# Expert stage of a two-block transformer kernel: first weight unit in half loads, modulation quarters a visit sooner, context squares on ScalarE and TensorE, the closing in another order

**Profile.** The page is one execution under the profiler, slowest core; times in us unless marked ns, Lnnn a source line. Parts: engine busy times, 40 slices in busy tenths (PEclk is TensorE's granted clock), DMA queues, the critical chain, the costliest instruction groups (busy, mean ns, idle before and its releaser), DMA issues.

```text
span 2219.4 us, 29248 instructions
## 1 busy us (share of the span) xinstructions
PE 2128.4 (96%) x11957; PEld 1805.3 (81%) x11957; DVE 1354.7 (61%) x1765; ACT 772.0 (35%) x1078; POOL 438.2 (20%) x212
## 2 busy tenths in 40 slices
PE   7987988999999999999999999999999998899998
PEld 7976776888888898758888888888888887679998
DVE  5657878587773258786677772256654236765444
ACT  4343456422222232463322222232222223354443
POOL 0010120122221101252122220112221111143432
PEclk9998989999999999999999999999999999999999
DMA  5227779365653336202456643346654336205664
GB/s 165 95 70 250 254 233 302 88 181 170 189 168 88 94 122 177 76 1 83 129 174 184 180 138 92 103 122 180 185 179 121 92 95 170 76 1 152 178 168 149
DMA packets 415003, 314.93 MB, mean 142 GB/s; under 512 B 27519, under 2 KB 373510, under 8 KB 414870
## 3 DMA queue, kind: packets, MB, share of 16 engines
q1 hardware_dynamic: 375312, 237.43, 36.8%
q10 hardware_dynamic: 39558, 75.64, 10.6%
HBM read 311.97 MB, written 1.05 MB: 141 GB/s over the span
## 4 chain that ended last, share of the span: by engine, by line
PE 83%; DVE 9%; ACT 3%; DMA 1%; issue 1%; POOL 1%; SPq 1%; DVEq 0%; ACTq 0%
PE ps L2060 23%; PE ps L2062 22%; PE ps L2061 22%; DVE w_lo L1194 3%; PE ps L2242 2%; PE ps L2053 2%; ACT w_hi L724 2%; PE ps L2859 1%; PE ps L2821 1%; PE ps L2605 1%; PE ps L2606 1%; PE ps L2607 1%; DVE st L1892 1%; DMA raw<-in_w_in 1%; SPq L693 1%
## 5 line engine op out<-in xcount | busy, mean ns | idle before, releaser
L2060 PE MATMUL ps<-u_hi,w_hi 128*128 128x512 f32 (+2 forms) x2112 | 742.9, 352 | 16.5 <-DVE u_lo L1285 6.4
L2062 PE MATMUL ps<-u_hi,w_lo 128*128 128x512 f32 (+2 forms) x2112 | 731.7, 346 | 0.0
L2061 PE MATMUL ps<-u_lo,w_hi 128*128 128x512 f32 (+2 forms) x2112 | 731.5, 346 | 0.0
L1194 DVE TENSOR_TENSOR w_lo<-raw,w_hi 128x2048 fp32r<-128x2048 f32 (+1 forms) x215 | 452.6, 2107 | 303.4 <-ACT w_hi L724 303.3
L724 ACT CAST w_hi<-raw 128x2048 fp32r<-128x2048 f32 (+1 forms) x215 | 374.6, 1744 | 465.2 <-PE ps L2062 402.2
L2060 PEld LDWEIGHTS ps<-u_hi,w_hi 128*128 128x128 f32 x2112 | 403.1, 191 | 69.1 <-DVE w_lo L1194 9.0
L2062 PEld LDWEIGHTS ps<-u_hi,w_lo 128*128 128x128 f32 x2112 | 403.0, 191 | 48.9
L2061 PEld LDWEIGHTS ps<-u_lo,w_hi 128*128 128x128 f32 x2112 | 403.2, 191 | 46.9
L1974 POOL TENSOR_TENSOR hf_lo<-tmp_b,hf_hi 128x512 fp32r<-128x512 f32 (+1 forms) x88 | 240.7, 2735 | 702.4 <-ACT hf_hi L864 702.4
L1213 DVE SCALAR_TENSOR_TENSOR ada_acc<-ada_w,sc_c,ada_acc 128x512 f32<-128x512 f32 x420 | 319.8, 819 | 7.6 <-DMA ada_w<-in_w_ada 1.7
L2060 PE MATMUL ps<-hf_hi,w_hi 128*128 128x512 f32 (+1 forms) x770 | 270.5, 351 | 0.3 <-POOL hf_lo L1974 0.2
(11 more groups left out here) (402 smaller groups left out, 2167.1 us busy)
## 6 DMA issues: line engine op xcount, KB each, us to landing
ada_w<-in_w_ada ACTq DMA_DIRECT2D x144, 512.0 KB, 4.0
raw<-in_w_ffn_gate SPq DMA_DIRECT2D x88, 512.0 KB, 4.0
raw<-in_w_ffn_up SPq DMA_DIRECT2D x88, 512.0 KB, 5.3
raw<-in_w_in SPq DMA_DIRECT2D x52, 512.0 KB, 4.9
raw<-in_w_ffn_down SPq DMA_DIRECT2D x64, 384.0 KB, 3.4
raw<-in_w_ffn_down SPq DMA_DIRECT2D x64, 320.0 KB, 4.0
raw<-in_w_expert_down SPq DMA_DIRECT2D x26, 512.0 KB, 4.6
raw<-in_w_expert_gate SPq DMA_DIRECT2D x25, 512.0 KB, 4.4
```

What stands on the lines that cost most here:

```text
L1194: tt(low, full, high.bitcast(F32), ALU.subtract).then_inc(lo_done.sem, 1)
L2060: mm(acc, w1, m_hi, start=(first and i == 0), stop=False)
L2061: mm(acc, w1, m_lo, start=False, stop=False)
L2062: ins = mm(acc, w2, m_hi, start=False, stop=(last and i == n - 1))
```

**Starting point.**

| | before |
|---|---|
| time, median of 3 runs (lowest to highest) | 2219.78 us (2217.41 to 2222.10) |
| time of the profiled execution / its span | 2221.2 / 2219.4 us |
| granted TensorE clock, mean of the span | 0.98 |
| TensorE busy | 2128.4 us (96%) |
| VectorE / ScalarE / GpSimd busy | 1354.7 (61%) / 772.0 (35%) / 438.2 us (20%) |
| read from HBM | 311.97 MB, 141 GB/s over the span |

**Task.**

```python
# first block, its end
p_group  = softmax(u @ w_router_group + b)        # 4 groups, one is chosen for a token
p_expert = softmax(u @ w_router_expert + b)       # 4 experts of that group, the two best are kept
y = sum(share[e] * (silu(u @ w_gate[e]) * (u @ w_up[e])) @ w_down[e])
x = rms_norm(h + y, final_norm_w)                 # 256 tokens x 1024
# second block, its start
mod_x = silu(c) @ w_ada[l] + b_ada[l]
h  = h  + 0.5 * g1  * swiglu(modulate(rms_norm(h,  norm_ffn1[l]), sh1, sc1), ...)
hc = hc + 0.5 * cg1 * swiglu(modulate(rms_norm(hc, norm_ffn1[l]), csh1, csc1), ...)   # context rows
```

**Change tried.**

- The first expert unit is loaded by four transfers and split in two halves, and TensorE waits for the halves one by one. Six gathers, not four, stand before its first product. VectorE's place for the first three units among the gathered rows and the router's work moves.
- The quarters of the modulation are (1..3), (4..6), ... a visit; quarter 0 goes ahead of visit 0. In visit 0 both steps' gates come before the quarters. Chunk 0 is complete at visit 1, chunk 2 at visit 4.
- The slot shares are made in two parts, tiles 0 and 1 before visit 1, the rest in visit 2.
- The context squares leave GpSimd: ScalarE squares eight rows in visits 4 and 5, TensorE adds them by eight products with a matrix of 1/D in visits 5 and 6.
- A context row's factor product (VectorE) and its rounded parts stand in two visits, one after the other.
- In the last visit the second of VectorE's two splits for the next block comes after the closing row sums; two scatters go into visits 13 and 14; the means of the closing norm move behind all scatters, into the next block's first product. The norm that writes the first block's result comes before the third unit of the next block, not before its first.
- All tiles of the shared region start 32 B later.

```diff
-        start = (nc.sbuf_base + 31) // 32 * 32
+        start = (nc.sbuf_base + 31) // 32 * 32 + 32
...
-                q0, q1 = (3 * n, 3 * n + 3) if n < 4 else (n + 8, n + 9) if n < 8 else (0, 0)
-                return [(q // 4, q % 4) for q in range(q0, q1)], {2: 0, 3: 1, 5: 2, 8: 3}.get(n)
+                q0, q1 = (1, 4) if n == 0 else (3 * n + 1, 3 * n + 4) if n < 4 else (n + 9, n + 10) if n < 7 else (0, 0)
+                return [(q // 4, q % 4) for q in range(q0, q1)], {1: 0, 3: 1, 4: 2, 8: 3}.get(n)
...
# ScalarE, rounding a unit
+                if u == M0:
+                    act.wait_ge(unit_done.sem, w_prior[u] + 1)
+                    act.wait_ge(ld_first, 32)
+                    nc.scalar.copy(w_view(w_hi, u_hi, u)[:, 0:4, :], raw_view(u)[:, 0:4, :]).then_inc(ev["first_high"], 1)
+                    act.wait_ge(raw_full[raw_of[u]], 32 * raw_count[u] + 32)
+                    nc.scalar.copy(w_view(w_hi, u_hi, u)[:, 4:KD, :], raw_view(u)[:, 4:KD, :]).then_inc(hi_done.sem, 1)
+                    return
...
# ScalarE, visits 4 and 5
+                if v in (4, 5):
+                    if v == 5:
+                        act.wait_ge(ev["ctx_half"], 1)
+                    for k in range(4 * (v - 4), 4 * (v - 4) + 4):
+                        nc.scalar.activation(square_row(k), h2[:, k, SEQ:T2], ACT.Square).then_inc(ev["ctx_sq"], 1)
...
# VectorE, the visits
                 for i in steps_of(v):
                     gated(i)
                     if complete is not None and i == steps_of(v)[0]:
                         ada_out(complete)
-                    if pair and i % 2 == 0:
-                        ada_quarter(*work[1 if v else 0])
+                    if pair and v and i == 2 * v:
+                        ada_quarter(*work[1])
+                if v == 0:
+                    ada_quarter(*work[0])
+                    split_lo(u + 3)
+                    ada_quarter(*work[1])
                 if v == VISITS - 1:
                     hidden_low(STEPS - 1)
-                split_lo(u + (4 if v else 3))
-                for c, quarter in work[2 if pair and v else 1 if pair else 0:]:
-                    ada_quarter(c, quarter)
-                split_lo(u + (5 if v else 4))
+                split_lo(u + 4)
+                if work:
+                    ada_quarter(*work[-1])
+                if 0 < v < VISITS - 1:
+                    split_lo(u + 5)
...
# GpSimd
-            pool.wait_ge(unit_done.sem, down_unit(PER_GROUP - 1) + 1)
-            context_squares()
...
# TensorE
-            for k in range(4):
+            for k in range(6):
                 gather(k)
-            begin(M0, None)
+            pe.wait_ge(ev["first_low"], 1)
             for k in range(KD):
-                if k == 4:
-                    begin(M0 + 1, None)
+                if k in (2, 4):
+                    begin(M0 + k // 2 - 1, None)
...
-                if v == 6:
-                    pe.wait_ge(ev["ctx_squares"], 1)
+                if v in (5, 6):
                     pe.wait_ge(mod_done.sem, mod_done.at(3))
-                    mm(ps[:, 4, SEQ:T2], ones_d, rstd[:, SEQ:T2], start=True, stop=True).then_inc(ev["ctx_ms"], 1)
+                    for k in range(4 * (v - 5), 4 * (v - 5) + 4):
+                        pe.wait_ge(ev["ctx_sq"], k + 1)
+                        ins = mm(ps[:, 4, SEQ:T2], ones_d, square_row(k), start=(k == 0), stop=(k == KD - 1))
+                    ins.then_inc(ev["ctx_half" if v == 5 else "ctx_ms"], 1)
...
+                if v in (13, 14):
+                    pe.wait_ge(ev["place_rows"], TILES)
+                    scatter(v - 13, 0, TILES - 1)
             turn_hidden(STEPS - 1)
-            pe.wait_ge(ev["place_rows"], TILES)
-            scatter(0, 0, TILES - 1)
-            scatter(1, 0, TILES - 1)
+            scatter(2, 0, TILES - 1)
             begin(down_unit(VISITS - 1), None)
             down_part(STEPS - 1, VISITS - 1, True)
-            for k in (2, 3):
-                pe.wait_ge(ev["m_hid"], STEPS)
-                scatter(k, 0, TILES - 1)
+            scatter(3, 0, TILES - 1)
...
-                scatter(k, 0, TILES)
-                final_mean(k - 4)
+                scatter(k, 0, TILES)
...
# VectorE, after the closing row sums
+            split_lo(M1 + 1)
```

More of the change, by code:

```diff
@@ L396, in program @@
             "o_sum", "o_out", "chunk_state", "state", "silu_r", "o_sq", "o_ms", "o_root", "r_split", "gla_out", "gla_hi", "gated", "logits", "logits_out", "logits_turned", "g_shift", "g_exp",
-            "out_left", "out_right", "fin_sq", "ctx_squares", "ctx_ms", "ctx_root", "ctx_rstd", "e_shift", "e_exp",
+            "out_left", "out_right", "fin_sq", "ctx_ms", "ctx_root", "ctx_rstd", "e_shift", "e_exp",
             "u_turned", "u_rows", "group_hot", "positions", "counts", "places", "last_places", "order_known", "gathered", "x_high", "x_low",
-            "spilled", "xb_high", "xb_low", "shares", "slot_shares", "shares_out", "m_silu", "first_gate", "m_hid", "hid_turned", "ht_high", "ht_low",
+            "spilled", "xb_high", "xb_low", "shares", "slot_shares", "shares_out", "first_high", "first_low", "ctx_sq", "ctx_half", "m_silu", "first_gate", "m_hid", "hid_turned", "ht_high", "ht_low",
             "y_high", "y_low", "place_turned", "place_rows", "row_sums", "fin_means")}
@@ L488, in program @@
         Y_BANKS = (2, 6, 2, 2, 2)
-        ROW_BANKS = (6, 7, 0, 1, 6, 7, 2, 3)
-        CONTEXT_ROWS = {9: (0, 1), 10: (1, 2), 11: (2, 3), 12: (3, 4), 13: (4, 5), 14: (5, 7), 15: (7, 8)}
+        ROW_BANKS = (6, 7, 4, 5, 2, 3, 6, 7)
+        CONTEXT_ROWS = {9: (0, 1), 10: (1, 2), 11: (2, 3), 12: (3, 4), 13: (4, 6), 14: (6, 8)}
         def tile_out(t, part):
@@ L497, in row_sum, with square_row @@
         def row_sum(k):
-            c0 = SEQ * (k in (4, 5))
-            return ps[:, ROW_BANKS[k], c0:c0 + SEQ]
-        def final_square(k):
+            return ps[:, ROW_BANKS[k], 0:SEQ]
+        def square_row(k):
             c0 = SEQ * (k // 2 % 2)
@@ L575, in unit @@
                     sp.wait_ge(lo_done.sem, before + 1)
-                for dst, src in parts(eighths(u) if M0 <= u < M1 else raw[:, raw_of[u], :]):
-                    sp.dma_start(dst, src).then_inc(raw_full[raw_of[u]], 16)
+                for n, (dst, src) in enumerate(parts(eighths(u) if M0 <= u < M1 else raw[:, raw_of[u], :])):
+                    sp.dma_start(dst, src).then_inc(ld_first if u == M0 and n < 2 else raw_full[raw_of[u]], 16)
             def linear(stg, w, col0=0, units=None, order=None):
@@ L637, in parts @@
                         r = by_eighths(r)
-                        return [(r[:, m:KD:2, :], of(a[w])[:, 4 * j:4 * j + 4, :]) for m, w in enumerate(("w_expert_gate", "w_expert_up"))]
+                        n = 2 if i == 0 and j == 0 else 4
+                        return [(r[:, 2 * k + m:2 * k + 2 * n:2, :], of(a[w])[:, 4 * j + k:4 * j + k + n, :])
+                                for k in range(0, 4, n) for m, w in enumerate(("w_expert_gate", "w_expert_up"))]
                     return parts
@@ L851, in high_rows, with ffn_up @@
                                          bias=mod[:, t0 + k, v:v + 1]).then_inc(n["hi"].sem, 1)
-            def ffn_up(stg, sig, T, n_units, hi, ada):
+            def ffn_up(stg, sig, T, n_units, hi, ada, before_third=None):
                 for n in range(n_units):
+                    if n == 2 and before_third:
+                        before_third()
                     for c, quarter in ada_at(ada, n)[0]:
@@ L966, in _ @@
             plain_high_rows("ffn1", SEQ)
+            ada_load(0, 0, 0)
+            ada_load(0, 0, 1)
             for j in range(8):
@@ L979, in _ @@
                 nc.scalar.copy(x_hi[:, k, :], ps[:, GATHER_BANKS[k % 2][0], :]).then_inc(ev["x_high"], 1)
-                if k in (3, 5, 7):
-                    split_hi(M0 + k // 2 - 1)
+                if k in (4, 6, 7):
+                    split_hi(M0 + (k - 3) // 2)
             def hidden_high(i):
@@ L998, in _ @@
                 u = gate_unit(v)
[L999 to L1003, removed]
-                    hidden_high(steps_of(v - 1)[0])
-                if v and len(steps_of(v - 1)) > 1:
-                    hidden_high(steps_of(v - 1)[1])
-                if v:
+                pair = len(steps_of(v)) > 1
+                if v:
+                    if loads:
+                        ada_load(0, *loads[0])
+                    hidden_high(steps_of(v - 1)[0])
+                    if pair:
+                        ada_load(0, *loads[1])
+                    if len(steps_of(v - 1)) > 1:
+                        hidden_high(steps_of(v - 1)[1])
+                    if v - 1 in CONTEXT_ROWS and v == VISITS - 1:
+                        high_rows("l0a", 0, 0, *CONTEXT_ROWS[v - 1])
                     split_hi(u + 3)
@@ L1014, in _ @@
                     nc.scalar.activation(gated_up[:, i % 2, :], ps[:, i % 2, 0:HID], ACT.Silu).then_inc(ev["m_silu"], 1)
```

(119 more changed lines are left out.)

20 lines of the change are left out of this document (8 added, 12 removed).

**Forecast.** The prediction took TensorE's stops for VectorE or GpSimd in the expert stage, twice followed by a lower clock, as the limit. Gains of 3, 5, 7 and 3 us sum to 18, 15 kept: 2205 us, between 2196 and 2216 us.

**Effect.** Change in run time: -1.3%.

The changed kernel takes 2190.24 us, median of 4 runs (2189.74 to 2191.03), against 2220.20 us (2217.41 to 2222.10) for the kernel before in the same session: 30.0 us less, ratio 0.9866 with a 95% interval of 0.9849 to 0.9883. The forecast was 2205 us with a range of 2196 to 2216 us: the direction was right, the gain was half of the real one.

A forecast was written before the change was run, and what follows sets the result against it.

The forecast's parts named there:

- The 32 B I count as nothing: Whole shared region: starting its tiles 32 B later was given no gain or loss, like the work moved behind the first products.
- Context squares: TensorE's 6.3 us wait for GpSimd goes, some 4 us of clock return, eight products cost 3 us: 7 us net.
- Visit 1: Wait for the hidden rows' low part, 8.5 us at its longest: 5 us gained with the clock, not all.
- First unit: TensorE's 5.1 us wait for the whole unit's low part: half a unit and two more gathers ahead gain 3 us.
- Closing: Wait of 2.9 us for the last tile's low part, plus two scatters moved into earlier visits: 3 us gained.
- The later visits move data at a share of 0.94, so some comes back as waits: Later expert visits: with VectorE's total also unchanged, some gain returns as waits, so 15 us of 18 us is kept.
- The rival: Products awaiting ScalarE's squares and splits behind quarters make new stops with lower clocks: 2226 us; chance 0.06 for slower by over 0.2%.

**Why the prediction was right in direction and wrong in size.**

That TensorE stops at a few places in the experts and runs at a lower granted clock behind some of them was read rightly. It was not all that bounds the kernel. The change gained 30.0 us, mainly from three causes: 32 B of address (11 us in the changed kernel), the context squares off GpSimd (10.9 us), and the context rows spread over two visits (4.5 to 7.5 us). Each was measured by taking that part alone out of the changed kernel. The three need not add up exactly, as the 32 B alone gained only 6.2 us. The forecast of 15 us had one of them, too small, and none of the other two.

- **"The 32 B I count as nothing": the step that failed most.** With the 32 B taken back alone the changed kernel took 2201.2 us instead of 2190.2. Products with one operand in the region (the part of the on-chip memory that is used again from stage to stage) start every 227 ns instead of 234 ns, and each of the next block's first three down stages takes 121.9 instead of 124.7 us. With the 32 B alone, the kernel before gained only 6.2 us (2213.5 against 2219.7), mostly because TensorE then waited 9.1 us instead of 6.3 us for GpSimd in visit 6. Nothing in the one trace of before said that 7 ns could be had; but it did show the same shape of product at 227 ns with both operands outside the region and 234 ns with one inside, and this was there to be seen. On this, the Trainium skill says in "SBUF — State Buffer", section "Who interferes with whom", that TensorE has two read ports, one for the moving operand and one for weight loads, independent of each other. The runs differ from this: the interval follows the distance between the two operands, 234 ns, or 227 ns with the region 32 B nearer to the weights and everything else equal.
- **Context squares: forecast 7 us net, measured 10.9 us.** The mechanism was right: a wait of 6.3 us for GpSimd, then products at half rate. The 3 us for the added products were right too (eight take 3.5 us). The clock was misread. The forecast took 8.2 us of lost clock from the windows of 290 to 330 us and counted 4 us as coming back. But the 0.83 from 310 to 330 us belongs to another place, visit 8, where the clock was 0.61 from 315 to 323 us, and visit 8 still shows 0.88 in the changed kernel. Behind the stop for GpSimd, visit 6 lost 21.2 x 0.24 = 5.1 us, and all of it came back: visit 6 fell from 21.2 to 12.0 us, at clock 1.00, with four of the added products in it. With the squares back on GpSimd the changed kernel took 2201.1 us instead of 2190.2. TensorE then stopped 4.8 us for GpSimd in visit 6, and 2.3 us for VectorE in visit 5, with clocks of 0.74 and 0.86 over these visits.
- **Visit 1: forecast 5 us, came as 3.2 us over visits 0 and 1.** The wait of TensorE for the hidden rows' low part was 8.5 us and is 7.5 us. The forecast said that one of VectorE's three quarters leaves this place for the gathers. One did, but the next quarter took its place. In the changed kernel VectorE is busy but for 0.3 us from 180.1 us, where the quarters begin, to 192.9 us, where the hidden rows' low part begins: three quarters of 2.7 us and two splits of 2.3 us stand ahead of it. The clock fell there as before (0.72 after, 0.74 before). Of the 3.2 us, some 0.4 us come from the 32 B, which alone took these visits from 48.55 to 48.12 us. This move was not undone by itself.
- **First unit: forecast 3 us, 1.4 us came.** The wait fell from 5.1 to 1.3 us, but two of the gathers that filled it had stood behind it before and had to run anyway. From the router's first product to the first expert product it took 21.0 us before and 19.6 us after (20.9 to 21.4 us in the four traces with the old order, 19.6 to 19.7 us in the four with the new).
- **Closing: forecast 3 us, about 3.3 us came.** Up to the next block's first product 6.0 us were gained, and 2.7 us given back in the stage behind it, where four more of the means now stand among the products and a wait for the first rounded rows grew from 0.2 to 0.9 us. These are readings of the two traces; the closing was not undone by itself.
- **"The later visits move data at a share of 0.94, so some comes back as waits": wrong.** The share of 0.94 (312 GB/s) was taken as a ceiling. Visits 11 to 13 ran at 0.90 and 300 GB/s before and run at 1.07 and 354 GB/s now. The limit there was a ring of hand-overs between VectorE and ScalarE of 10.12 us (a chain that comes back to where it began once a visit), in which a context row's factor product stood between two splits. With the row's work back in one visit, the changed kernel took 2197.8 us instead of 2190.2, and visits 10 to 14 took 51.9 us instead of 46.1 us. The chain of waits showed the ring before the change, and the prediction didn't look at it: it gave the context rows no term.
- **The rival, new stops with a lower clock behind them, came in part and was outweighed.** Visit 4 grew from 13.6 to 18.4 us, visit 9 from 9.0 to 11.0 us: 6.8 us. The modulation's sums for one chunk now stand in visit 4, right behind a stop of 1.8 us that the kernel before has there too. Behind them products start every 0.43 us, and the clock of the visit is 0.81 where it was 1.00. With the 32 B taken back the sums stand there as well, the clock stays at 1.00 and visit 4 takes 15.4 us: so an estimated 3.0 us are the clock, and the rest mostly the sums. In visit 9 TensorE stands 2.1 us for no releaser that the profile shows. The cause of that, and of the clock in visit 4, was not isolated. The 2226 us named for the rival don't follow from its condition: two stops of 8.5 us without any gain make 2220 + 17 = 2237 us.

**What to carry to other kernels.**

A wait is worth more than its length when the granted clock falls behind it: with stops of 4.8 and 2.3 us put back, and some 3 us of products saved by it, the kernel took 10.9 us more. Low clocks in neighbouring windows need not belong to one stop, so look for the stop ahead of each. Where TensorE isn't busy throughout and no single wait is long, follow the chain that ended last over one round of the loop: if its length is the visit's length, the fix is to take a hand-over out of the ring, by doing half of a small job one visit later. And compare the start-to-start time of equal products over the kernel: if it differs by which tiles they read, moving one tile by 32 B is an experiment of one line.

**What the runs showed of the hardware.**

- The start-to-start time of a 128x512 product depends on the distance between its two operands in the on-chip memory. For products with one operand in the region it was 234 ns at the distance of before, 227 ns with the two 32 B nearer, and 234 ns again with both moved by 32 B. With the two 32 B farther apart it was as slow as before in the down stages (124.6 us a stage, against 124.7 and 121.9 us), and 229.5 ns in the experts' products. Products between tiles outside the region were at 227 ns in all of these. Narrower products gained nothing: those of 256 columns in the first down stage went from 128.7 to 130.0 ns in the mean, and the fourth down stage, made of them, took 64.5 us before and 65.1 us after.
- A GpSimd product or addition of 128x256 float32 in the kernel before took 0.61 to 0.75 us beside VectorE instructions that read one input from `ps`, 0.94 or 1.07 us beside VectorE's modulation products, and 2.54 to 2.72 us when it began while VectorE's split ran, which reads two tiles of the on-chip memory:

```profile
285.00 1.06 POOL L1999 TENSOR_TENSOR rstd<-rstd,tmp_b 128x256 f32<-128x256 f32 x1
286.14 2.54 POOL L1998 TENSOR_TENSOR tmp_b<-h 128x256 f32<-128x256 f32 x1
288.76 2.65 POOL L1999 TENSOR_TENSOR rstd<-rstd,tmp_b 128x256 f32<-128x256 f32 x1
```

```profile
285.39 2.81 DVE L1194 TENSOR_TENSOR w_lo<-raw,w_hi 128x2048 fp32r<-128x2048 f32 x1
...
288.47 2.36 DVE L1194 TENSOR_TENSOR u_lo<-h,u_hi 128x2048 fp32r<-128x2048 f32 x1
```

The slow GpSimd instructions end 0.5 to 0.6 us after a split does (288.68 after 288.20, 291.41 after 290.83), and the split at 285.39 us took 2.81 instead of 2.29 us. The Trainium skill ("SBUF — State Buffer", section "Who interferes with whom") says that a VectorE instruction with two inputs in SBUF contends with a GpSimd instruction that reads SBUF, and that the port pair they share is an exclusive lock. These rows agree. That is a second reason to keep such work off GpSimd while VectorE splits.
